# Order of the matrix engine's work in the second layer's heads: projection and products with values before the next scores

### What is the reference?

```python
def attend(args):
    ...
    sc = jnp.einsum('bqgjd,bgqnld->bgjqnl', q_blk, k_sel).astype(jnp.float32) * scale
    sc = jnp.where(dist_s >= 0, sc - slopes[:, :, None, None, None] * dist_s, NEG_INF)
    p_s = jax.nn.softmax(sc.reshape(b, g, hpg, blk, top_n * Ls), axis=-1).reshape(sc.shape)
    o_s = jnp.einsum('bgjqnl,bgqnld->bqgjd', p_s.astype(v_sel.dtype), v_sel)
    ...
    sc = jnp.where(vis_w, sc - slopes[:, :, None, None] * dist_w.astype(jnp.float32), NEG_INF)
    p_w = jax.nn.softmax(sc, axis=-1).astype(v_w.dtype)
    o_w = jnp.einsum('bgjqk,bkgd->bqgjd', p_w, v_w)
    o = g_blk[..., 0:1] * o_c + g_blk[..., 1:2] * o_s + g_blk[..., 2:3] * o_w
    return o.astype(x.dtype)
...
return o.reshape(b, s, h * d) @ w_o
```

### What was edited?

In each step TensorE projects an earlier pair's outputs and multiplies the last pair's probabilities by the values first, and then writes the scores two pairs ahead. The other engines' lists are as they were.

```diff
             for i in range(HEAD_PAIRS):
-                if i + 2 < HEAD_PAIRS:
-                    nsa_scores(i + 2)
                 if i >= 2:
                     project("nsa", 0, 0, (i - 2,))
                 if i == 1:
...
                         drained(pe, src)
                 if i:
                     values_of(i - 1)
+                if i + 2 < HEAD_PAIRS:
+                    nsa_scores(i + 2)
                 probs_T(i)
             values_of(HEAD_PAIRS - 1)
```

### What did one profiled run look like?

The page is one execution under the profiler, slowest core; times in us unless marked ns, Lnnn a source line. Parts: engine busy times, 40 slices in busy tenths (PEclk is TensorE's granted clock), DMA queues, the critical chain, the costliest instruction groups (busy, mean ns, idle before and its releaser), DMA issues.

```text
span 748.9 us, 9033 instructions
## 1 busy us (share of the span) xinstructions
PE 710.2 (95%) x3418; PEld 369.2 (49%) x3418; DVE 218.8 (29%) x765; ACT 143.6 (19%) x387; POOL 20.4 (3%) x38
## 2 busy tenths in 40 slices
PE   8999999999999998999999978999999999998995
PEld 7875546433333333335888855646433333332331
DVE  0246546312101210205002486636422101210205
ACT  0106602211101110101102286602211101110100
POOL 1210000000000000002000000000000000000000
PEclk9999999999999999999999999999999999999998
DMA  8993147899999999998983330056899999999992
GB/s 323 413 413 136 40 186 304 342 431 427 428 426 431 424 428 429 426 363 317 384 310 123 112 113 1 2 224 250 329 431 428 426 431 424 427 428 428 429 368 82
DMA packets 31275, 240.38 MB, mean 321 GB/s; under 512 B 2448, under 2 KB 4800, under 8 KB 18304
## 3 DMA queue, kind: packets, MB, share of 16 engines
q1 hardware_dynamic: 29856, 234.96, 76.9%
q0 software_dynamic: 1376, 4.84, 1.7%
HBM read 236.64 MB, written 3.15 MB: 320 GB/s over the span
## 4 chain that ended last, share of the span: by engine, by line
PE 79%; DMA 12%; DVE 7%; issue 1%; SPq 0%; ACT 0%; DVEq 0%
PE bank L928 37%; DMA weight_slots<-in_moe_w 11%; PE bank L1207 7%; PE bank L828 7%; PE bank L947 6%; PE bank L1057 3%; PE bank L1037 2%; DVE work L1990 2%; PE bank L881 2%; PE bank L1344 2%; PE bank L1283 1%; PE bank L1225 1%; PE bank L1291 1%; DMA weight_slots<-in_mla_w_in 1%; PE bank L1110 1%
## 5 line engine op out<-in xcount | busy, mean ns | idle before, releaser
L928 PE MATMUL bank<-weight_slots,work 128*64 128x512 f32 x960 | 210.9, 594 | 4.7 <-DMA weight_slots<-in_moe_w 3.5
L928 PEld LDWEIGHTS bank<-weight_slots,work 128*64 128x64 f32 x960 | 69.3, 137 | 141.3 <-issue 139.7
L928 PE MATMUL bank<-work 128*64 128x512 f32 x448 | 127.0, 594 | 6.5 <-DMA tokens<-in_moe_w 5.4
L1368 ACT ACTIVATE work<-bank 128x256 f32<-128x256 f32 (+5 forms) x104 | 48.7, 494 | 250.2 <-PE bank L983 149.4
L928 PEld LDWEIGHTS bank<-work 128*64 128x64 f32 x448 | 39.7, 137 | 89.0 <-issue 87.4
L1803 DVE TENSOR_TENSOR work<-work,bank 128x512 f32<-128x512 f32 x16 | 11.0, 688 | 217.7 <-PE bank L928 217.7
L947 PE MATMUL bank<-work 128*128 128x512 f32 x128 | 61.2, 606 | 0.0
L828 PE MATMUL bank<-weight_slots,work 128*128 128x512 f32 x128 | 59.4, 603 | 0.0
L928 PE MATMUL bank<-tokens,work 128*64 128x512 f32 x128 | 56.4, 594 | 0.0
L1207 PE MATMUL bank<-tokens,weight_slots 128*128 128x256 f32 x256 | 55.7, 379 | 0.0
L1207 PEld LDWEIGHTS bank<-tokens,weight_slots 128*128 128x128 f32 x256 | 48.6, 190 | 6.8 <-issue 0.2
(11 more groups left out here) (203 smaller groups left out, 625.7 us busy)
## 6 DMA issues: line engine op xcount, KB each, us to landing
weight_slots<-in_moe_w SPq DMA_DIRECT2D x52, 2048.0 KB, 21.6
work<-in_moe_w SPq DMA_DIRECT2D x28, 2048.0 KB, 23.4
tokens<-in_moe_w SPq DMA_DIRECT2D x8, 2048.0 KB, 25.7
weight_slots<-in_moe_w SPq DMA_DIRECT2D x16, 1024.0 KB, 13.5
weight_slots<-in_nsa_w_in SPq DMA_DIRECT2D x4, 2048.0 KB, 18.7
weight_slots<-in_mla_w_o SPq DMA_DIRECT2D x2, 2048.0 KB, 32.0
weight_slots<-in_nsa_w_o SPq DMA_DIRECT2D x2, 2048.0 KB, 15.4
weight_slots<-in_mla_w_kvb SPq DMA_DIRECT2D x1, 2048.0 KB, 20.3
```

What stands on the lines that cost most here:

```text
L928: ins = pe.matmul(out[CAP * x:CAP * (x + 1), :], src(x, k), ws[x][:, k, cols], start=(k == 0), stop=(k == chunks - 1))
L1368: return act.activation(out, in_, ACT.Copy)
```

### How long did it take before?

| | before |
|---|---|
| time, median of 3 runs (lowest to highest) | 752.05 us (750.65 to 754.35) |
| the profiled execution's own time | 750.69 us |
| its span | 748.9 us |
| TensorE busy, matmuls (share of the span) | 710.2 us (95%) |
| VectorE busy | 218.8 us (29%) |
| ScalarE busy | 143.6 us (19%) |
| the span's chain that ended last: TensorE, DMA, VectorE | 79%, 12%, 7% |
| read from HBM | 236.64 MB |

### What happened to the run time?

Faster: a run takes 1.0% less time than it did.

The changed kernel takes 744.32 us (median of 4 runs, 742.98 to 745.31), against 751.35 us before (4 runs, 750.56 to 754.35): a ratio of 0.9895, 95% interval 0.9867 to 0.9924. That is 7.0 us less by the medians, 7.9 us by the ratio and 7.7 us by the two profiled executions, whose spans are 748.9 and 741.2 us. The profiled execution of the changed kernel, 742.98 us, is the fastest of its four.

What follows compares the result with a forecast made beforehand. No engine is full in the heads; a circle of waits between VectorE and TensorE sets 7.24 us a step. Removing 6.5 us of waits, less about 1 us lost, leaves nearly 5.5 us gained: 746.5 us, range 744.5 to 749.5.

Steps and rivals of the forecast that it cites:

- The wait of 1.3 us in five steps, 6.5 us: In the second layer's heads, TensorE's wait for VectorE's reduction would go: 1.3 us from five steps, 6.5 us.
- That TensorE's own work stays 5.9 us a step: In the heads' steady step, 7.24 less 1.3 leaves TensorE's own 5.9 us; VectorE and ScalarE, about 5.2 each, fit under it.
- About 1 us lost to ScalarE's copies and at the end: First values product waits for ScalarE's copies, last transposes and products for exponentials and copies: about 1 us against the gain.
- That the gain passes to the end: After the heads, projection follows at once and expert weight loads start earlier by the same amount, keeping nearly 5.5 us.
- The slower way, one circle of 9.6 us through ScalarE: In the heads, values, scores, reduction, exponentials, copies close into 9.6 us a step: 12 us more, 764 us; slower 0.03.

### Why was the prediction right in its mechanism and wrong in its size?

The kernel before takes 751.35 us and the changed one 744.32; forecast were 746.5, from 744.5 to 749.5, and faster by over 0.5% at 0.85. The direction and the mechanism came as forecast, the gain was 7.0 us and not 5.5. Two terms were off to the same side: TensorE's own work was put too long and the loss to ScalarE's copies too large. (In what follows the heads are the stretch from the third pair's scores to the last product with values.)

**The main cause.** In every steady step the two engines waited for each other in one circle: TensorE wrote the next scores, projected and multiplied by the values; VectorE copied those outputs before it reduced the scores; and only after the reduction could TensorE write scores again, 7.24 us a step. With projection and values ahead of the scores they run during the reduction. TensorE's idle time in the heads fell from 6.65 us to 0.26, which is 6.39 of the 7.84 us that the heads lost (49.44 to 41.60). Two kernels show that it is this circle: with TensorE's order left as it was and only VectorE's copy put behind the next reduction the step fell to 5.88 us and the kernel took 744.43 us; with the projection alone ahead of the scores, which leaves the circle closed, the step was 6.38 us and the kernel 748.12.

**The wait of 1.3 us in five steps, 6.5 us.** Right: 6.39 measured. The first of the five has no copy of outputs ahead of it, only VectorE's scaling and reductions; it stayed, 1.3 us, where only VectorE's copy was moved.

**That TensorE's own work stays 5.9 us a step.** This term was mis-sized, for I took the order to cost nothing by itself. The step takes 5.69 us; TensorE's busy time in the heads fell by 1.45 us, 42.79 to 41.34, for the same instructions. That is the rest of the 7.84. The largest part is the projection: 1.05 us behind the scores, whose weights use 64 rows, and 0.86 behind the transposes, whose weights are 128x128 like its own, in four steps 0.76 us. With the values first, then the projection, then the scores, no wait for a reduction came back and the projection was 1.06 again, and a step was 0.15 us longer than where values, scores and projection follow each other in that order. The scores take 1.49 instead of 1.56 where they need not wait, 0.35 in five steps. The rest are the first pair's products with values (0.63 behind the scores, 0.43 behind the transposes) and the last transposes (1.73 instead of 1.47 us), which had started piece by piece as VectorE finished. These 1.45 us stand in the profiled executions; the kernel's time does not resolve such a difference, for with only VectorE's copy moved it was 744.43 us, against 744.32, though there the projections stay long and the heads took 43.78 us, 2.2 more. The Trainium skill, TensorEngine Tiling (Array Packing), section Key Properties, says that changing the tiling mode, and not just the tile, drains the engine. This trace agrees as far as it goes: behind the 64-row scores the projection's weight loads leave a gap of 0.33 us and start with its products, behind the transposes they follow without one.

**About 1 us lost to ScalarE's copies and at the end.** I set 1 us against the gain, for first products waiting for ScalarE's copies and for waits at the end. This step failed. TensorE is idle for 0.26 us in all, 0.13 in the first and in the last step, the only ones that have no projection ahead of their values, and that of the last step was there before the change. In the others the projection stands between the transposes and the values and gives ScalarE the time. With the values alone moved ahead the loss does appear, 0.20 us a step and one wait of 0.6 for a copy, and the kernel took 746.53 us. At the end TensorE did not run out of work either: it stays full through the last two steps but for those 0.13 us. ScalarE needs 5.2 us a step, less than TensorE's 5.69, which fits that.

**That the gain passes to the end.** Right but for 0.4 us: behind the heads the kernels take 262.69 and 263.10 us, with DMA equally busy (0.88).

**The slower way, one circle of 9.6 us through ScalarE.** With the scores behind ScalarE's copies, values, scores, reduction, exponentials and copies could have followed one another in every step. This circle did not close: a pair's exponentials and copies lie in different steps of ScalarE's list, and it waits only 0.52 us a step. ScalarE is near the limit all the same: with the values alone ahead of the scores, the chain of waits runs once, late in the heads, through its copies and exponentials (472.96 to 479.11 us).

The sum would have been 6.4 for the wait and 1.45 for the changes of form and the restarts, 7.8 us in the heads, where I had 6.5 less 1.

### What carries over to other kernels?

When two engines wait for each other in a loop in which neither is full, follow the chain once around a step and ask which item on it is there only because of an in-order list; moving that item on either engine opens the circle, and what remains is the fuller engine's own work. Among orders that open it equally, the traces here favour work whose weights have the same form side by side (0.19 us a step, too little to be seen in the kernel's time), and something that needs nothing fresh between a product and the copy that its successor reads (0.20 us a step and one wait of 0.6). Before cutting a group of products that fill half the rows each, count the columns of both halves: with the scores cut in two and the transposes put between, a step was 0.78 us longer, more than the changes of form explain.

### What did the runs show of the hardware?

Going over to 128x128 weights from weights of 64 rows or of 64 columns cost TensorE 0.15 us (transposes, 0.44 to 0.59) to 0.20 us (projection, 0.86 to 1.05 or 1.06) in float32, with no wait in it. What the way back costs is not shown: no pair of kernels has the scores with and without such a change ahead of them.

TensorE's first product that reads a ScalarE copy starts 0.14 us after the copy has ended, where it has to wait for it; the profile calls up to 0.13 us of such a wait "issue".

TensorE's granted clock fell to its lower level (1.2 GHz of 2.4) for a time between 420 and 430 us in all seven traces, where TensorE was busy without a pause. In two of them, those with the projection or the values alone ahead, it fell once more near 440 us. In the windows view of the latter:

```profile
425.00:430.00 5.00, 5.00 (x13) 4.01 (x14) 3.89 (x8) 0.63 (x1) 0.00 (x0) 0.50 0.42 180
...
435.00:440.00 5.00, 3.33 (x19) 2.44 (x17) 3.35 (x17) 3.04 (x15) 0.00 (x0) 1.00 0.54 157
440.00:445.00 5.00, 4.70 (x21) 3.54 (x22) 4.89 (x33) 3.19 (x14) 0.00 (x0) 0.66 0.62 264
```

The first scores there took 2.83 us instead of 1.56. The kernel before was as idle in its window from 435 to 440 us (busy 3.22 of 5.00) and kept its clock. That profiled execution, 749.37 us, lies above the same kernel's others (745.27 to 747.30), and its mean granted clock is the lowest, 0.986 against 0.989 to 0.991; that the clock is the reason is likely, but not shown, as the others have no trace.
